# Key banks, sample stores and first splits of a hybrid decoder layer, rearranged

## The edit

Five things are changed. The transposed keys go through two PSUM banks (4 and 5) instead of four (3, 6, 4, 5), so a page waits for the copy of two pages earlier instead of four, and the waits for the last key copies ahead of the transposed probabilities go. The projection of unit U_HG leaves the last sample and stands at the start of stage 4; the last sample's probabilities use bank 3 like the others. The split of the second unit is made in stage 4 (`hi` at the head of each HGRN2 head instead of before its last but one output tile, `lo` ahead of the heads). The four small stores of `k_sample`, `v_sample`, `logf_prompt` and `logf_sample` go from SyncE, behind the first key pages, to GpSimd at the end of stage 2, which waits for them before the barrier. VectorE's wait for them in the first sample goes, and later counts are made smaller by 64.

```diff
@@ -484,14 +484,6 @@
             sp.wait_ge(new_stashed, G)
             for part in range(2):
                 load_pages(page, sK, ck_v, sk_landed, part)
-            sp.wait_ge(tok_copied, 6 * G)
-            sp.dma_start(k_sample[0].rearrange("b l h d -> (b l) (h d)"), k_new_tok[:, :]).then_inc(rows_stored, 16)
-            sp.dma_start(v_sample[0].rearrange("b l h d -> (b l) (h d)"), v_new[:, :]).then_inc(rows_stored, 16)
-            sp.wait_ge(lf_out_copied, 1)
-            sp.dma_start(logf_prompt[0, 0].rearrange("(t p) h -> p t h", p=P),
-                         lf_out[:, 0:NT * FH].rearrange("p (t h) -> p t h", h=FH)).then_inc(rows_stored, 16)
-            sp.dma_start(logf_sample[0].rearrange("b l h -> (b l) h"), lf_out[0:TS, NT * FH:NT * FH + FH])\
-                .then_inc(rows_stored, 16)
             for e in order:
                 sp.wait_ge(done_of[e], 2)
             with sp.Fori(0, NB - 1) as b:
@@ -528,7 +520,7 @@
             for s in range(3):
                 load_x(s)
             load_out(4)
-            sp.wait_ge(rows_stored, 64 + 16)
+            sp.wait_ge(rows_stored, 16)
             for v in range(3):
                 load_rows(v, rows_p[v], rows_s[v], rows_landed)
                 load_out(5 + v)
@@ -553,7 +545,7 @@
                     load_x(s + 3)
             for j in range(2, 2 * UT):
                 load_mlp(0, j)
-            sp.wait_ge(rows_stored, 64 + 32)
+            sp.wait_ge(rows_stored, 32)
             load_rows(3, post2_p, post2_s, rows_landed)
             with sp.Fori(1, NMB) as it:
                 for j in range(2 * UT):
@@ -679,7 +671,15 @@
                     pool.wait_ge(scores_ready, 16 * g + 16)
                     past_waits(pool, "pool")
                     pick_heads(g + 1)
+            pool.dma_start(k_sample[0].rearrange("b l h d -> (b l) (h d)"), k_new_tok[:, :]).then_inc(stored, 16)
+            pool.dma_start(v_sample[0].rearrange("b l h d -> (b l) (h d)"), v_new[:, :]).then_inc(stored, 16)
             pool.wait_ge(kv_stored, 32 * G)
+            pool.wait_ge(lf_out_copied, 1)
+            pool.dma_start(logf_prompt[0, 0].rearrange("(t p) h -> p t h", p=P),
+                           lf_out[:, 0:NT * FH].rearrange("p (t h) -> p t h", h=FH)).then_inc(stored, 16)
+            pool.dma_start(logf_sample[0].rearrange("b l h -> (b l) h"), lf_out[0:TS, NT * FH:NT * FH + FH])\
+                .then_inc(stored, 16)
+            pool.wait_ge(stored, 64)
             phase_end(pool, "pool", 2)
 
 
@@ -971,7 +971,7 @@
             def odd_keys(b):
                 for t in range(1, NPG, 2):
                     act.wait_ge(sk_tr, 8 * b + (t + 1))
-                    ACTIVATE(sKT[:, :, P * t:P * t + P], bank(6 - t % 4 // 2).rearrange("p (g c) -> p g c", c=P), ACT.Copy)\
+                    ACTIVATE(sKT[:, :, P * t:P * t + P], bank(5).rearrange("p (g c) -> p g c", c=P), ACT.Copy)\
                         .then_inc(sk_copied_act, 1)
 
             def sample(b, last=False):
@@ -987,11 +987,11 @@
             with act.Fori(0, NB - 1) as b:
                 sample(b)
             sample(NB - 1, last=True)
-            hi(U_HG, 4, 0, 1)
             phase_end(act, "act", 3)
 
 
             with act.Fori(0, HH) as h:
+                hi(U_HG, 4, h, 1)
                 act.wait_ge(unit_done, 4 * h + (U_HG + 1))
                 a0 = acc(U_HG % 2)
                 ACTIVATE(hK, a0, ACT.Sigmoid, scale=-1.0)
@@ -1014,14 +1014,13 @@
                 ACTIVATE(hS, acc((U_HG + 1) % 2), ACT.Silu).then_inc(acc_read, 1)
                 for t in range(NT + 1):
                     r = P if t < NT else TS
-                    if t == NT - 1:
-                        hi(U_HG, 4, h, 5)
                     act.wait_ge(ho_ready, (NT + 1) * h + t + 1)
                     ACTIVATE(h_otok[0:r, t, :], bank(4 + t % 2 if t < NT else 6, 0, P, rows=r), ACT.Copy).then_inc(ho_copied, 1)
                     act.drain()
                     ACTIVATE(hF[0:r, P * (t % 2):P * (t % 2) + P], h_otok[0:r, t, :],
                              ACT.Square, accum_out=h_ms[0:r, t:t + 1])
                 act.drain().then_inc(hss_ready, 1)
+            hi(U_MG, 0, 0, 1)
             phase_end(act, "act", 4)
 
 
@@ -1347,7 +1346,7 @@
             def even_keys(b):
                 for t in range(0, NPG, 2):
                     dve.wait_ge(sk_tr, 8 * b + (t + 1))
-                    v.tensor_copy(sKT[:, :, P * t:P * t + P], bank(3 + t % 4 // 2).rearrange("p (g c) -> p g c", c=P))\
+                    v.tensor_copy(sKT[:, :, P * t:P * t + P], bank(4).rearrange("p (g c) -> p g c", c=P))\
                         .then_inc(sk_copied_dve, 1)
 
             def largest(b):
@@ -1369,7 +1368,7 @@
                 if not last:
                     even_keys(b + 1)
                 dve.wait_ge(sp_tr, b + 1)
-                v.tensor_copy(sPT[:, 0:4, :].rearrange("p a b -> p (a b)"), bank(0 if last else 3))
+                v.tensor_copy(sPT[:, 0:4, :].rearrange("p a b -> p (a b)"), bank(3))
                 if not first:
                     mixed(b - 1)
                 v.tensor_copy(sPT[0:TS, NPG, :], bank(2, P, 2 * P, rows=TS)).then_inc(spt_ready, 1)
@@ -1379,8 +1378,6 @@
                 if not (last or before_last):
                     queries(b + 2)
                 dve.drain()
-                if first:
-                    dve.wait_ge(rows_stored, 64)
                 dve.wait_ge(spv_done, b + 1)
                 v.tensor_scalar(sO, bank(7, 0, P), rinv[:, 0:1], None, ALU.mult).then_inc(so_copied, 1)
 
@@ -1393,7 +1390,6 @@
                 sample(b)
             sample(NB - 2, before_last=True)
             sample(NB - 1, last=True)
-            lo(U_HG, 4, 0, 1)
             mixed(NB - 1)
             phase_end(dve, "dve", 3)
 
@@ -1481,6 +1477,7 @@
                     v.scalar_tensor_tensor(mixed_head[:, a:b], src, vec[:, V_ON:V_ON + 1], hS[:, a:b], ALU.mult,
                                            ALU.mult).then_inc(ho_mixed, 1)
 
+            lo(U_HG, 4, 0, 1)
             with dve.Fori(0, HH - 1) as h:
                 head(h)
             head(HH - 1, last=True)
@@ -1854,10 +1851,10 @@
                 for t in range(NPG):
                     if t % 4 == 0:
                         pe.wait_ge(sk_landed[t // 4], 64 * b + 64)
-                    if t >= 4:
-                        pe.wait_ge((sk_copied_dve, sk_copied_act)[t % 2], 4 * b + t // 2 - 1)
+                    if t >= 2:
+                        pe.wait_ge((sk_copied_dve, sk_copied_act)[t % 2], 4 * b + t // 2)
                     for g in range(G):
-                        last = tr(bank((3, 6, 4, 5)[t % 4], P * g, P * g + P), sK[:, t, P * g:P * g + P], ident[:, :])
+                        last = tr(bank(4 + t % 2, P * g, P * g + P), sK[:, t, P * g:P * g + P], ident[:, :])
                     last.then_inc(sk_tr, 1)
 
             def by_pair(out, weights, moving, start, stop):
@@ -1891,19 +1888,15 @@
             def sample(b, first=False, last_one=False):
                 if not last_one:
                     keys(b + 1)
-                    pe.wait_ge(sk_copied_dve, 4 * b + 7)
-                    pe.wait_ge(sk_copied_act, 4 * b + 7)
                 pe.wait_ge(sexp_ready, b + 1)
                 past_waits(pe, "pe")
                 for t in range(NPG):
-                    tr(bank((0 if last_one else 3) if t < 4 else 6, P * (t % 4), P * (t % 4) + P), sP[:, P * t:P * t + P], ident[:, :])
+                    tr(bank(3 if t < 4 else 6, P * (t % 4), P * (t % 4) + P), sP[:, P * t:P * t + P], ident[:, :])
                 tr(bank(2, P, 2 * P, rows=TS), sP[:, PAST:PAST + TS], ident[:, :])
                 if not first:
                     output_columns(b - 1)
                 pe.drain().then_inc(sp_tr, 1)
-                if last_one:
-                    project(pe, U_HG, U_HG % 2)
-                else:
+                if not last_one:
                     scores(b + 1)
                 pe.wait_ge(spt_ready, b + 1)
                 pe.wait_ge(spt_high, b + 1)
@@ -1995,6 +1988,7 @@
                 last.then_inc(ho_tr, 1)
                 pe.wait_ge(ho_mixed, 2 * h + 1)
 
+            project(pe, U_HG, U_HG % 2)
             with pe.Fori(0, HH - 1) as h:
                 head(h)
             head(HH - 1)
```

More of the change, by code:

```diff
@@ L230, in build_layer @@
             sem, ("relu_ready", "u_hi_ready", "u_lo_ready", "down_copied", "down_free"))
-        fin_sum, fin_scaled, fin_ready, fin_added, merged_split = map(
-            sem, ("fin_sum", "fin_scaled", "fin_ready", "fin_added", "merged_split"))
+        stored, fin_sum, fin_scaled, fin_ready, fin_added, merged_split = map(
+            sem, ("stored", "fin_sum", "fin_scaled", "fin_ready", "fin_added", "merged_split"))
         order = ("pe", "act", "dve", "pool")
```

## What the kernel has to compute

```python
def token_mixer(h, lw, lb, s0, past):
    hq, hf, hi, hg, fq, fk, fv, ff, mg = jnp.split(h @ lw['w_in'], SPLIT_IDX, axis=-1)
    # A. HGRN2: 4 heads, state 128x128, chunks of 32
    o_h, s_new = hgrn_chunked(q_h, k_in, hi, g_log, s0)
    o_h = rmsnorm(o_h, lw['hg_onorm']) * silu(hg)
    # B. FoX: 8 heads of 64, causal softmax with a cumulative log-forget bias;
    #    a sample attends over 1024 paged keys / values and its 8 new ones
    logf = log_sigmoid(ff + lw['fox_b_f'])
    kk, vv, lf_all = concat(past_k, k_f), concat(past_v, v_f), concat(past_lf, logf)
    D = cumsum(lf_all)
    s = einsum('bqhd,bkhd->bhqk', q, kk) * scale + Dq - Dk      # masked, softmax
    o_f = einsum('bhqk,bkhd->bqhd', softmax(s), vv)
    y = (g_h * (o_h @ lw['w_br_h']) + g_f * (o_f @ lw['w_br_f'])) @ lw['w_out']
    return y, (k_f, v_f, logf, s_new)      # keys, values, logf and states are outputs too

x = x + gt1 * rmsnorm(y, lw['n1_post'])
h = rmsnorm(x, lw['n2_pre']) * (1.0 + sc2) + sh2
x = x + gt2 * rmsnorm(square(relu(h @ lw['w_up'])) @ lw['w_down'], lw['n2_post'])
```

## Where the time went without the edit

| | |
|---|---|
| median of 3 runs | 2066.84 us (2066.05 to 2072.51) |
| the profiled execution | 2072.51 us, its span 2071.0 us |
| TensorE busy (PE) | 1930.6 us, 93% |
| VectorE / ScalarE / GpSimd busy | 716.3 / 600.5 / 403.9 us |
| chain that ended last | PE 81%, DVE 5%, issue 4%, ACT 3%, DMA 2% |
| key pages, SyncE's queue | 64 of 256 KB, 5.4 us to landing |
| value pages, GpSimd's queue | 64 of 256 KB, 4.7 us to landing |

### One profiled run, no edit

One profiled execution on the slowest core, in us unless ns is written; L12 is line 12 of the kernel. 1 busy time (PEld: TensorE's weight loads), 2 busy tenths in 40 slices (PEclk: granted clock), 3 DMA queues, 4 the chain that ended last, 5 costly groups with the idle time before them and its releaser, 6 DMA issues.

```text
span 2071.0 us, 32200 instructions
## 1 busy us (share of the span) xinstructions
PE 1930.6 (93%) x12640; PEld 1619.9 (78%) x12640; DVE 716.3 (35%) x975; ACT 600.5 (29%) x869; POOL 403.9 (20%) x438
## 2 busy tenths in 40 slices
PE   4988989688899999999999999999999999999996
PEld 2777867566777877777777778899999999999976
DVE  3634243453445445111121354322222232222235
ACT  5545344332333322110111233322232222222221
POOL 2222021132112112100010043221121303031203
PEclk9999999899999999999999999999999999999998
DMA  7111011386111111432232342211111111111132
GB/s 281 34 30 43 21 43 32 129 316 222 51 43 32 50 49 28 130 92 82 81 96 87 111 136 67 67 41 42 50 41 43 48 41 47 44 41 51 41 117 87
DMA packets 137680, 159.87 MB, mean 77 GB/s; under 512 B 10697, under 2 KB 111354, under 8 KB 136442
## 3 DMA queue, kind: packets, MB, share of 16 engines
q1 hardware_dynamic: 119568, 104.94, 16.5%
q0 software_dynamic: 15776, 46.68, 7.4%
q10 hardware_dynamic: 2250, 7.04, 0.9%
HBM read 142.72 MB, written 15.91 MB: 77 GB/s over the span
## 4 chain that ended last, share of the span: by engine, by line
PE 81%; DVE 5%; issue 4%; ACT 3%; DMA 2%; POOLq 1%; SPq 1%; POOL 1%; PEld 1%; DVEq 0%; ACTq 0%; PEldq 0%
PE psum L273 42%; PE psum L2193 16%; PE psum L2040 6%; PE psum L2087 4%; PE psum L1785 2%; DVE work L1455 2%; DMA work<-in_cache_k 1%; PE psum L1798 1%; DVE nmax L1294 1%; ACT work L945 1%; PE psum L2142 1%; PE psum L1866 1%; PE psum L1860 1%; PE psum L2014 1%; SPq L471 1%
## 5 line engine op out<-in xcount | busy, mean ns | idle before, releaser
L273 PE MATMUL psum<-h_hi,w_hi 128*128 128x288 f32 (+1 forms) x1776 | 400.2, 334 | 11.0 <-POOLq L715 4.0
L273 PE MATMUL psum<-h_lo,w_hi 128*128 128x288 f32 (+1 forms) x1776 | 393.1, 330 | 0.0
L273 PE MATMUL psum<-h_hi,w_lo 128*128 128x288 f32 (+1 forms) x1776 | 392.4, 330 | 0.0
L273 PEld LDWEIGHTS psum<-h_hi,w_hi 128*128 128x128 f32 x1776 | 270.0, 189 | 46.5 <-issue 18.6
L261 DVE TENSOR_TENSOR w_lo<-w_raw,w_hi 128x1024 fp32r<-128x1024 f32 x108 | 165.5, 1533 | 379.2 <-ACT w_hi L255 372.1
L273 PEld LDWEIGHTS psum<-h_lo,w_hi 128*128 128x128 f32 x1776 | 270.7, 189 | 26.7
L273 PEld LDWEIGHTS psum<-h_hi,w_lo 128*128 128x128 f32 x1776 | 269.9, 189 | 26.5
L812 POOL TENSOR_TENSOR work<-work 128x1088 f32<-128x1088 f32 x56 | 142.2, 2540 | 505.7 <-ACTq L1134 505.7
L2193 PE MATMUL psum<-u_hi,w_hi 128*128 128x288 f32 (+1 forms) x672 | 148.7, 330 | 0.0
L2193 PE MATMUL psum<-u_lo,w_hi 128*128 128x288 f32 (+1 forms) x672 | 147.8, 328 | 0.0
L2193 PE MATMUL psum<-u_hi,w_lo 128*128 128x288 f32 (+1 forms) x672 | 147.2, 327 | 0.0
(11 more groups left out here) (357 smaller groups left out, 2373.7 us busy)
## 6 DMA issues: line engine op xcount, KB each, us to landing
w_raw<-in_w_in SPq DMA_DIRECT2D x44, 512.0 KB, 3.9
work<-in_cache_k SPq DMA_DIRECT2D x64, 256.0 KB, 5.4
work<-in_cache_v POOLq DMA_DIRECT2D x64, 256.0 KB, 4.7
work<-in_ada_w POOLq DMA_DIRECT2D x32, 512.0 KB, 4.1
w_raw<-in_w_mlp_up SPq DMA_DIRECT2D x32, 512.0 KB, 4.0
w_raw<-in_w_mlp_down SPq DMA_DIRECT2D x32, 512.0 KB, 3.5
work<-in_ada_w SPq DMA_DIRECT2D x8, 1024.0 KB, 16.2
out<-work POOLq DMA_DIRECT2D x12, 512.0 KB, 4.0
```

The lines of the kernel that those rows point to most:

```text
L273: last = nc.tensor.matmul(out[:, a:b], w, m[:, k, a:b], start=(k == 0 and w is wh and m is h_hi), stop=(k == KD - 1 and w is wl))
```

## Expected

No single engine was taken to bound the stage where eight samples attend over 1024 cached keys. Keys +9, last sample +3, stores +3 and late splits 0 gave +15 us on 2066.8: 2081 us predicted, range 2070 to 2093.

## Timing with the edit

The edit cost 0.65% of the run time.

| | before | changed |
|---|---|---|
| median | 2068.28 us (7 runs, 2063.32 to 2074.80) | 2079.36 us (7 runs, 2076.68 to 2090.86) |
| span of the profiled execution | 2071.0 us | 2089.8 us |
| TensorE busy | 1930.6 us | 1945.3 us |

The ratio is 1.0065, 95% interval 1.0043 to 1.0087: the changed kernel is 0.65% slower. That is 9 to 18 us, 13.4 us by the ratio. The medians differ by 11.1 us. Of the seven runs of the changed kernel four took 2076.7 to 2079.4 us and three 2087.6 to 2090.9 us.

The account below looks back on a forecast made before the run.

Parts of the forecast that it names:

- Keys, forecast +9 us: Eight samples' attention: two banks make a sample's keys about 6 us, 2.3 more, 18 us in all; half taken, +9 us.
- The absorption: Samples' attention: TensorE's existing waits, 13.7 us for keys and 6.8 for values, absorb part of 18 us; half taken.
- later transposes make the next loads later: Samples' attention: the next pages load only once the old are transposed, so loads start later; no separate size given.
- Last sample, forecast +3 us: End of the samples' stage: the moved 12.24 us projection no longer fills the last values' wait; less 1.13 us, net +3.
- the values land 4 us late: Last sample: the last values land, by estimate, some 4 us after 503.5, a wait the projection had filled.
- 1.13 us for the lower half's split: End of the samples' stage: the lower half's 1.13 us leaves it, set against the wait for the last values.
- Stores, forecast +3 us: Barrier of stage 2: issues leave SyncE's path, the last 0.89 us, but GpSimd waits for the stores; +3 us.
- the forecast's picture: Barrier of stage 2: GpSimd waits until the four stores have landed, and every engine waits for GpSimd; within +3 us.
- the key pages delay the stores: Barrier of stage 2: the four stores land behind the first 2 MB of keys; within the stores' +3 us.
- Late splits, forecast 0: Heads of stage 4: the later splits inside the heads lie under a projection and cost 0.

## Review

### Why the prediction was right in its total and wrong in its terms

The forecast was 2081 us, +15 us; measured were +13.4 us by the ratio (9 to 18). The place of the cost, around the samples' attention, was right. Three terms made the sum, and their errors cancelled; that the total came within 2 us is luck. The main causes are two: the projection that no longer fills the wait for the last value pages (5.5 to 6 us), and the four stores that GpSimd issues just ahead of a barrier (about 3.5 us at the first sample).

**Keys, forecast +9 us: the step that failed.** Two banks were forecast to make a sample's keys 2.3 us longer, 18 us in all, half of it absorbed by waits. The first half held in kind: the trace has 1.44 us for two pages where the forecast had 1.6, and 5.4 us for a sample instead of 3.7, 1.7 more. The absorption was far more than half. With the two banks alone the kernel took 1.0011 times as long (0.9985 to 1.0038), and with four banks put back into the changed kernel 1.0057 instead of 1.0065. TensorE's waits for pages fell by 10.8 us while 7.0 us of waiting for VectorE came. From the first to the last sample's probabilities it took 84.1, 84.7 and 84.0 us in the three kernels with two banks, and 81.3 to 87.0 (mean 83.5) in the six with four. The samples themselves went differently. Up to the seventh sample, TensorE transposed the probabilities of successive samples 10.6 to 17.2 us apart with four banks, mostly a short step of 10.9 us and a long one of 12 to 17 us that held waits for pages, 12.5 us in the mean of the six traces. With two banks the steps were 12.2 to 12.7 us, but for one of 13.4, 12.6 us in the mean. The last step is 7.9 us in all nine traces. The chain of waits before had the page loads in it:

```profile
482.18 9.94 DMA work<-in_cache_k
492.24 1.96 PE psum L1860 x16
```

In the changed kernel it has no load from the first sample's probabilities until the last sample, but VectorE's copies (L1349) and TensorE's transposes (L1857) in turn:

```profile
453.84 0.67 PE psum L1857 x4
454.54 0.70 DVE work L1349
455.28 0.67 PE psum L1857 x4
455.98 0.70 DVE work L1349
```

So before, the samples went at the pace of the page loads, 4 MB for each; after, transposes and copies set the pace, and it came out the same within 0.1 to 0.2 us for a sample. From 415 to 500 us the DMA engines were busy 0.86 of the time before and 0.89 after. The longer transposes fitted into what TensorE had waited for anyway, and they used it up. The forecast's sentence that later transposes make the next loads later isn't borne out from the first sample's probabilities on, where the two groups of traces differ by less than 1 us. Ahead of them there is a cost when the stores are moved too: from ScalarE's last copy of stage 2 to the first sample's probabilities it took 31.2 and 31.6 us with two banks and 29.0 to 29.9 with four.

**Last sample, forecast +3 us: mechanism right, size about half.** By the traces this is the largest cause. The projection of 12.24 us had filled the time in which the last value pages landed. With it moved, from the last sample's transposed probabilities to the transposes behind the first head's projections it took 64.3 us in the changed kernel, 64.5 with projection and splits moved alone and 65.5 in the changed kernel with four banks; where the projection stayed in the last sample it was 57.9 to 59.3 us in six traces. That is 5.5 to 6 us. The run with projection and splits moved alone took 1.0034 (1.0009 to 1.0060), and with the projection put back the changed kernel fell from 1.0065 to 1.0038 (1.0020 to 1.0056). TensorE's timeline in the changed kernel (start, us, engine, line; L1886 transposes the output of the sample before, behind the last probabilities, L1863 the products with values) shows the wait:

```profile
504.51 0.27 PE L1886 MATMUL psum<-ident,work 128*128 128x128 f32 x1
508.40 1.39 PE L1863 MATMUL psum<-work 128*32 128x128 f32 x32 [3.61 <-DMA work<-in_cache_v]
511.58 1.94 PE L1863 MATMUL psum<-work 128*32 128x128 f32 x32 [1.79 <-DMA work<-in_cache_v]
513.45 0.65 PE L1863 MATMUL psum<-new_tok,work 64*32 64x128 f32 x8
```

The forecast had the values land 4 us late. The first half did (3.61 us of waiting); the second came 3 us later still and added 1.79, together 5.4 us. The forecast also left out the clock. The windows of the changed kernel give, behind the busy times, the granted clock, the DMA share and GB/s:

```profile
504.80:508.40 3.60, 0.00 (x0) 0.03 (x1) 1.33 (x5) 0.60 (x1) 2.15 (x4) 1.00 0.96 320
508.40:514.10 5.70, 3.91 (x72) 2.52 (x72) 0.00 (x0) 0.00 (x0) 0.00 (x0) 0.55 0.29 116
```

TensorE was idle for 3.6 us at a granted clock of 1.00, and in the stretch behind it the granted clock was 0.55, close to its 1.2 GHz level; the same products, which run in 2.28 us at the full clock behind the projection, took 3.98 us (1.39 + 1.94 + 0.65). The Trainium skill, TensorE: Matmul & The Clock Gate, Part 1, has activity release the throttle and idleness bring it back; the trace agrees.

The forecast took off 1.13 us for the lower half's split. It did leave the end of the stage, and the barrier took 4.2 us instead of 4.8 (514.17 to 518.33, against 518.08 to 522.88).

**Stores, forecast +3 us: right in size by the traces, but the wait in the program isn't what costs.** GpSimd was said to hold the barrier because it waits for the stores to land. The barrier did come late: from ScalarE's last copy to the memset behind it it took 7.5 to 8.0 us in the five kernels that issue from GpSimd ahead of the barrier, and 2.0 in the four that don't. But without the wait it still took 7.8 us, and the kernel 1.0037 (1.0014 to 1.0059), as with it (1.0030, 1.0007 to 1.0053). With the same issues behind the barrier it took 2.0 us and the kernel 1.0004 (0.9977 to 1.0030). So the barrier is held by GpSimd's drain at the phase end, behind its own DMA issues, whether or not the program waits. Of this delay of 5.5 us, 2.8 to 3.7 are left at the first sample's probabilities in the three kernels with four banks. With two banks it is 5.0 and 5.4, where TensorE's second pair of pages also waits 2.0 us for VectorE's first copy.

What the drain itself waits for stays open. Without the wait in the program the last store landed 5.6 us after its issue began, at 394.6 us, and the memset behind the barrier started at 395.0. With it the last store landed at 396.3 and the memset started at 396.9. That fits a drain that lasts until the stores have landed, which would leave the forecast's picture right and only the explicit wait superfluous; no run separates the two. The forecast had the key pages delay the stores, and no run tests that either. The Trainium skill, Perfetto Trace Analysis, section DMA Instruction — SWDGE (GPSIMD), has GpSimd's own cores generate the descriptors of a DMA issued there; the trace shows two issue rows of 0.93 and 0.53 us and then a drain that ends 5.5 us later, and no row says that descriptors are generated in it.

**Late splits, forecast 0: held.** With the projection back in place and the splits late, the stretch to the first head's transposes was 59.3 us, against 58.8.

The parts add up. By the runs with one part alone it is 0.30 + 0.11 + 0.34 = 0.75%, within the interval of 0.43 to 0.87% for the whole, but each of these has an interval of about 0.25% to either side. By the traces it is 5.0 us up to the first sample's probabilities, about 1 us for the samples (means of 84.3 us with two banks and 83.5 with four) and 5.5 us behind, some 11 us together. The medians of the two kernels differ by 11.1 us. The 13.4 us by the ratio also weigh in the three runs of the changed kernel that lie 10 us above its other four; the last section has what may be behind them, and whether it is stays open.

### What to carry to other kernels

Work that fills a wait for a load isn't free to move, even if its own time is the same wherever it stands: look up when the load behind it lands, to its last part, and count the lower clock behind the wait. Slower transposes or copies in a loop that is paced by its loads are paid from the waits for these loads; add up those waits before counting a cost. They are paid only once: here the samples had no wait for pages left afterwards, so by the chain of waits anything more on TensorE or VectorE would show in the time. In this kernel DMA issues from GpSimd just ahead of a barrier held the barrier through GpSimd's drain, whether or not the program waited for the data; the same issues behind the barrier cost nothing measurable.

### What the runs showed beyond that

Executions differ by about 20 us without any difference of the program: before, over 35 runs on one chip, ran from 2056.6 to 2080.0 us, the changed kernel over 7 from 2076.7 to 2090.9. One part of it is visible. In the traces of the changed kernel, of the one with only the banks changed and of the one with the stores issued behind the barrier, the matmuls of the up-projections take longer, at a granted clock of 1.00 in all traces. The groups of line L273 with 512 columns from 1350 to 1950 us, of the kernel before:

```profile
L273 PE MATMUL psum<-h_lo,w_hi 128*128 128x512 f32 x197 | 77.2, 392 | 0.0
```

and of the changed kernel:

```profile
L273 PE MATMUL psum<-h_hi,w_hi 128*128 128x512 f32 x192 | 77.0, 401 | 0.0
```

From the first up-projection to the end it took 810 to 811 us in these three and 801 to 802 us in the other six. Among the three is one with four banks, and among the six one with two banks (the changed kernel with the projection put back), so the banks don't decide it. One group of nine matmuls starts every 1.52 us there instead of 1.48; 32 units of 8 such groups make 10 us, and by 9.8 us the two profiled executions differ from the first up-projection on. The three runs of the changed kernel that lie 10 us above its other four would fit the same step, as its profiled execution took 2091.3 us, but they left no trace. What brings it about wasn't found.
